# One GLA and convolution layer on eight cores: the prefix summed in PSUM from last to first, loads repaced, evictions and fillers moved

**Profile.** One profiled execution on the slowest core, in us unless ns is written; L12 is line 12 of the kernel. 1 busy time (PEld: TensorE's weight loads), 2 busy tenths in 40 slices (PEclk: granted clock), 3 DMA queues, 4 the chain that ended last, 5 costly groups with the idle time before them and its releaser, 6 DMA issues.

```text
span 1474.7 us, 22658 instructions; the slowest of 8 cores (1464.9 to 1474.7 us)
## 1 busy us (share of the span) xinstructions
PE 1332.5 (90%) x7660; PEld 695.0 (47%) x7660; DVE 703.0 (48%) x1256; ACT 513.9 (35%) x1139; POOL 109.1 (7%) x208
## 2 busy tenths in 40 slices
PE   1349879997999899989999999999999999999997
PEld 0214434543455455544454555455555445555543
DVE  1346657733475777764232332882222553222387
ACT  1357647532444445441221111792111001111233
POOL 3100000001000000010122001010000001000000
PEclk9879979998999999999999999999999999999999
DMA  9933211224111102161565512823222106212122
GB/s 181 157 121 110 86 37 16 47 26 58 44 24 20 19 13 31 15 103 19 88 98 90 92 29 38 255 30 58 44 37 36 15 1 94 43 30 44 44 115 107
DMA packets 42796, 92.65 MB, mean 63 GB/s; under 512 B 5206, under 2 KB 8166, under 8 KB 42684
## 3 DMA queue, kind: packets, MB, share of 16 engines
q0 software_dynamic: 29264, 53.02, 24.7%
q1 hardware_dynamic: 13420, 38.20, 7.7%
HBM read 133.95 MB, written 10.25 MB: 98 GB/s over the span
## 4 chain that ended last, share of the span: by engine, by line
PE 71%; ACT 9%; DVE 7%; issue 6%; DMA 5%; POOL 0%; DVEq 0%; ACTq 0%; POOLq 0%; SPq 0%
PE psum L462 69%; ACT sb_arena L445 5%; DMA sb_wring<-wfm 3%; DVE sb_arena L448 3%; ACT sb_tmpB L445 2%; PE psum L465 2%; DVE sb_arena L456 1%; DMA sb_arena<-xp 1%; DVE sb_tmpB L456 1%; ACT sb_rstd L445 1%; DMA sb_wring<-w_in 1%; DVE sb_arena L459 1%; DVE sb_arena L452 1%; DVEq L170 0%; DVE sb_arena L453 0%
## 5 line engine op out<-in xcount | busy, mean ns | idle before, releaser
L462 PE MATMUL psum<-sb_arena,sb_wring 128*128 128x384 bf16 (+3 forms) x4448 | 830.3, 345 | 7.0 <-DVE sb_arena L459 2.7
L462 PEld LDWEIGHTS psum<-sb_arena,sb_wring 128*128 128x128 bf16 x4448 | 428.3, 98 | 378.5 <-issue 35.5
L462 PE MATMUL psum<-sb_wring,sb_arena 128*128 128x512 bf16 (+2 forms) x1596 | 353.6, 380 | 16.2 <-DMA sb_wring<-w_in 8.7
L445 ACT ACTIVATE sb_tmpB<-psum 128x384 f32<-128x384 f32 (+1 forms) x264 | 140.0, 531 | 598.6 <-PE psum L462 570.4
L448 DVE TENSOR_TENSOR sb_arena<-psum,sb_tmpB 128x384 bf16<-128x384 f32 (+5 forms) x254 | 148.3, 587 | 312.9 <-PE psum L462 273.2
L462 PEld LDWEIGHTS psum<-sb_wring,sb_arena 128*128 128x128 bf16 (+1 forms) x1596 | 156.2, 99 | 198.9 <-issue 24.0
L435 POOL DMA_DIRECT2D sb_wring<-wfm x140 | 75.0, 543 | 752.5 <-PE psum L462 695.8
L448 DVE TENSOR_TENSOR sb_tmpB<-psum,sb_tmpB 128x384 f32<-128x384 f32 (+2 forms) x80 | 47.8, 598 | 168.3 <-PE psum L462 166.4
L445 ACT ACTIVATE sb_arena<-sb_arena 128x1024 bf16<-128x1024 f32 (+2 forms) x67 | 67.7, 1016 | 88.7 <-DVE sb_arena L448 60.3
L448 DVE TENSOR_TENSOR sb_arena<-psum,sb_arena 128x512 f32<-128x512 f32 (+3 forms) x108 | 75.2, 696 | 38.9 <-PE psum L462 36.1
L445 ACT ACTIVATE sb_arena<-psum,sb_modT 128x128 bf16<-128x128 bf16 (+3 forms) x152 | 66.0, 510 | 52.3 <-DVE sb_modT L456 29.6
(11 more groups left out here) (93 smaller groups left out, 589.5 us busy)
## 6 DMA issues: line engine op xcount, KB each, us to landing
sb_wring<-wfm POOLq DMA_DIRECT2D x140, 256.0 KB, 8.1
sb_arena<-xm SPq DMA_DIRECT2D x32, 512.0 KB, 4.9
sb_arena<-xp SPq DMA_DIRECT2D x16, 512.0 KB, 14.2
ym<-sb_arena SPq DMA_DIRECT2D x16, 512.0 KB, 2.7
sb_wring<-w_ffn_out POOLq DMA_DIRECT2D x22, 256.0 KB, 4.4
sb_wring<-w_in POOLq DMA_DIRECT2D x16, 256.0 KB, 11.7
sb_wring<-w_mod POOLq DMA_DIRECT2D x16, 256.0 KB, 11.6
sb_wring<-w_o POOLq DMA_DIRECT2D x8, 256.0 KB, 4.8
```

The lines of the kernel that those rows point to most:

```text
L445: return P.op("act", lambda e: e.activation(out=out, in_=in_, func=func, **kw), reads=reads, writes=writes)
L462: return P.op("pe", lambda e: e.matmul(out, lhsT=lhsT, rhs=rhs, start=start, stop=stop), reads=reads, writes=writes)
```

**Timings so far.**

| What | Value |
|---|---|
| Time, median of 3 runs | 1478.5 us |
| Profiled execution, its own time | 1476.27 us |
| Its span on the slowest core | 1474.7 us |
| TensorE matmuls busy | 1332.5 us (90%) |
| VectorE / ScalarE busy | 703.0 us (48%) / 513.9 us (35%) |
| DMA engines' busy share, 0 to 50 us and 50 to 100 us | 0.98 and 0.77 |
| Chain of waits, piece at 64.71 us: DMA of prefix rows into the arena | 14.22 us |
| Chain of waits, piece at 347.26 us: DMA of w_in into the weight ring | 12.67 us |
| VectorE state accumulation in the prefix (L456, 128x1024 from PSUM) | 12 of 1276 ns, 15.3 us |

**Reference program.**

```python
h = rmsnorm(x, norm1_g) * (1 + sc1) + sh1          # sc1, sh1, ... = c @ w_mod + b_mod
q, k, v, g, a, cb, cc, ch, ga, gb = split(h @ w_in)
la = log_sigmoid(a @ w_alpha + b_alpha) / 16        # decay of each token, head and key channel
# gated linear attention, token by token, 4 heads of 128 x 256:
#   S_t = exp(la_t) * S_{t-1} + k_t^T v_t ;  o_t = (q_t / sqrt(128)) S_t
o = rmsnorm(o, gla_norm_g) * silu(g)
y_a = o @ w_gla_out
u = cc * ch                                         # causal convolution of width 3 over u
y_b = (cb * (u[t-2]*w0 + u[t-1]*w1 + u[t]*w2 + conv_b)) @ w_conv_out
x = x + g1 * ((sigmoid(ga) * y_a + sigmoid(gb) * y_b) @ w_o)
h = rmsnorm(x, norm2_g) * (1 + sc2) + sh2
x = x + g2 * ((silu(h @ w1) * (h @ w2)) @ w_ffn_out)
return rmsnorm(x, norm_f_g), final S, the last two rows of u
```

**Patch.**

- Prefix blocks go from last to first. The decay to the end of the prefix is carried in `nbP`, so keys of every block are scaled to the same point, and one PSUM accumulation of 16 tiles per head and half replaces four accumulations that were added in SBUF. It runs in pieces beside the last norm blocks and the gates. The transposed keys of all 16 tiles are kept, and VectorE evicts them instead of ScalarE.
- The input ring has 8 buffers (3 more for the next-to-last group). Loads of blocks 1 and 2 wait for the twelfth modulation weight, later ones for the block before them. Small constants are loaded after the norms. Prefix blocks are transposed into parts of hT. One of the two ScalarE evictions of a norm goes to VectorE in every other block.
- `mdregs` lists the ring slots of the modulation weights in their order; `wfm` takes a list of things to wait for. hTp is now three ranges of hT's columns; `xnM` counts 11 further tiles for the core's own rows.
- Five convolution steps stand between the output gates and the attention stage. ScalarE evicts both halves of the values.
- The carried states of the sample streams are scaled by their decay before the attention stage; in it, one VectorE operation per head adds the update from PSUM.
- In the merge stage, modulation and the small cache outputs are spread over all 80 steps (46 steps beside 80).

```diff
         xin, r_xin = ring("xin", U0, 4096, 4, "xin", F32)
+        xin2, r_xin2 = ring("xinB", D0 + 21504, 4096, 4, "xin", F32)
+        xin, r_xin = xin + xin2, r_xin + r_xin2
+        for s_ in (9, 11, 0):
+            xin.append(wring[:, s_:s_ + 2, :].rearrange("p a b -> p (a b)").bitcast(F32))
+            r_xin.append(Reg("xinW%d" % s_))
+            overlap(r_xin[-1], wregs[s_])
+            overlap(r_xin[-1], wregs[s_ + 1])
         xnb_, r_xnb = ring("xnb", U0, 2048, 2, "late")
...
+        xlast = [0]
         def norm_a(i, after=[]):
...
             for j, (src, R) in enumerate(tiles):
-                xi = rot("xin", 4)
-                xo = rot("xnP", NXN)
+                xi = 8 + j if i == NPB + NG - 2 else rot("xin", 8)
+                xlast[0] = xi
+                xo = rot("xnP", 16) if i < NPB else 16 + rot("xnM", 11)
                 dma("sp", xin[xi][0:R, :], src, after, [r_xin[xi]])
...
                         rr = [r_ps[b], r_modT[1], r_modT[0]]
-                        if kp % 2 == 0:
+                        if kp == 0 or (kp == 2 and i % 2):
                             act(o_, i_, AF.Identity, rr, [dregs[k]], scale=modT[:, 1, k, seq:seq + 1], bias=modT[:, 0, k, seq:seq + 1])
...
             if i < NPB:
-                return [(xp[(i * 4 + j) * 128:(i * 4 + j + 1) * 128, :], 128) for j in range(4)]
+                return [(xp[((NPB - 1 - i) * 4 + j) * 128:((NPB - 1 - i) * 4 + j + 1) * 128, :], 128) for j in range(4)]
             return [(xm[t * 128:(t + 1) * 128, :], 128) if t < NPT else (xs[:, :], 64) for t in GTILES[i - NPB]]
...
                 yield
-            ts(nbP[:, st, :], bcP[st][:, :, 511], -1.0 / 16, None, ALU.mult, None, r_bcP[st], [r_nbP[st]])
-            act(deP[:, st, :], nbP[:, st, :], AF.Exp, [r_nbP[st]], [r_deP[st]])
+            if pb == 0:
+                ts(nbP[:, st, :], bcP[st][:, :, 511], -1.0 / 16, None, ALU.mult, None, r_bcP[st], [r_nbP[st]])
+            else:
+                stt(nbP[:, st, :], bcP[st][:, :, 511], -1.0 / 16, nbP[:, 1 - st, :], ALU.mult, ALU.add, r_bcP[st] + [r_nbP[1 - st]], [r_nbP[st]])
             yield
...
-        def pre_state(pb):
+        def pre_ktm(pb):
             st = pb % 2
-            kts = []
             for t in range(4):
-                ki = rot("kdtmP", 5)
-                kts.append(ki)
+                ki = pb * 4 + t
                 b = newbank()
...
                     tr(psb(b)[:, h * 128:(h + 1) * 128], kdP[st][:, h, t * 128:(t + 1) * 128], identb[:, :], [r_kdP[st][h], r_identb], [r_ps[b]])
-                act(kdtmP[ki], psb(b)[:, 0:512], AF.Copy, [r_ps[b]], [r_kdtmP[ki]])
-                if t % 2 == 1:
-                    yield
-            bk = newbank()
-            for h in range(NH):
-                for t in range(4):
-                    mm(psf(bk)[:, h:h + 1], kdtmP[kts[t]][:, h * 128:(h + 1) * 128], onesb[:, :], t == 0, t == 3, [r_kdtmP[kts[t]], r_onesb], [r_ps[bk]])
-            if pb == 0:
-                cp(ksum[:], psf(bk)[:, 0:4], [r_ps[bk]], [r_ksum])
-            else:
-                tt(ksum[:], ksum[:], deP[:, st, :], ALU.mult, [r_ksum, r_deP[st]], [r_ksum])
-                tt(ksum[:], psf(bk)[:, 0:4], ksum[:], ALU.add, [r_ps[bk], r_ksum], [r_ksum])
+                cp(kdtmP[ki], psb(b)[:, 0:512], [r_ps[b]], [r_kdtmP[ki]])
+                yield
+        def pre_state():
+            NT = NPB * 4
+            xs_ = [xts[j // 4][j % 4][0] for j in range(NT)]
             for h in range(NH):
...
                 for hf in range(2):
-                    for t in range(4):
-                        xo = xts[pb][t][0]
-                        mm(psf(b + hf), kdtmP[kts[t]][:, h * 128:(h + 1) * 128], xnP[xo][:, hf * 512:(hf + 1) * 512], t == 0, t == 3,
-                           [r_kdtmP[kts[t]], r_xnP[xo]], [r_ps[b + hf]])
-                if pb == 0:
-                    cp(G32[h], psf2(b), [r_ps[b], r_ps[b + 1]], [r_G32[h]])
-                else:
-                    stt(G32[h], G32[h], deP[:, st, h:h + 1], psf2(b), ALU.mult, ALU.add, [r_G32[h], r_deP[st], r_ps[b], r_ps[b + 1]], [r_G32[h]])
-                yield
+                    for j in range(NT):
+                        mm(psf(b + hf), kdtmP[j][:, h * 128:(h + 1) * 128], xnP[xs_[j]][:, hf * 512:(hf + 1) * 512], j == 0, j == NT - 1,
+                           [r_kdtmP[j], r_xnP[xs_[j]]], [r_ps[b + hf]])
+                        if j % 8 == 7:
+                            yield
+                    (act(Gbf[h][:, hf * 512:(hf + 1) * 512], psf(b + hf), AF.Copy, [r_ps[b + hf]], [r_Gbf[h]]) if hf else
+                     cp(Gbf[h][:, hf * 512:(hf + 1) * 512], psf(b + hf), [r_ps[b + hf]], [r_Gbf[h]]))
+            b = newbank()
+            for h in range(NH):
+                for j in range(NT):
+                    mm(psf(b)[:, h:h + 1], kdtmP[j][:, h * 128:(h + 1) * 128], onesb[:, :], j == 0, j == NT - 1, [r_kdtmP[j], r_onesb], [r_ps[b]])
+            cp(ksum[:], psf(b)[:, 0:4], [r_ps[b]], [r_ksum])
+            yield
         def pre_final_a():
-            for h in range(NH):
-                act(Gbf[h], G32[h], AF.Copy, [r_G32[h]], [r_Gbf[h]])
             for h in range(NH):
...
                 mm(psf(b)[0:R, :], hT[:, k, c0:c0 + R], wv[k].row(hf * 512, 512), k == 0, k == KT - 1, [r_hT[k][g_], wv[k].reg], [r_ps[b]])
-            if hf == 0:
-                act(vtm[vi][0:R, 0:512], psf(b)[0:R, :], AF.Copy, [r_ps[b]], [r_vtm[vi]])
-            else:
-                cp(vtm[vi][0:R, 512:1024], psf(b)[0:R, :], [r_ps[b]], [r_vtm[vi]])
+            act(vtm[vi][0:R, hf * 512:(hf + 1) * 512], psf(b)[0:R, :], AF.Copy, [r_ps[b]], [r_vtm[vi]])
...
-        def gla_X(s):
-            X3 = Xs.rearrange("p (h v) -> p h v", h=NH)
-            tt(Xs, psum[:, 4:6, :].rearrange("p a b -> p (a b)"), s0s[s], ALU.add, [r_ps[4], r_ps[5], r_s0s[s]], [r_X])
-            for h in range(NH):
-                act(s0s[s][:, h * 256:(h + 1) * 256], X3[:, h, :], AF.Copy, [r_X, r_eb[h]], [r_s0s[s]], scale=eb[:, h, 16 + s:17 + s])
+        def gla_X(s, bks):
+            for h in range(NH):
+                stt(s0s[s][:, h * 256:(h + 1) * 256], psf(bks[h // 2])[:, (h % 2) * 256:(h % 2 + 1) * 256], eb[:, h, 16 + s:17 + s], s0s[s][:, h * 256:(h + 1) * 256],
+                    ALU.mult, ALU.add, [r_ps[bks[h // 2]], r_eb[h], r_s0s[s]], [r_s0s[s]])
             dma("sp", ss_o[s].rearrange("h p v -> p h v"), s0s[s].rearrange("p (h v) -> p h v", h=NH), [r_s0s[s]], [])
...
         run(norm_a(0))
-        setup_late()
+        dma("pool", wa[:], wa_d.rearrange("p (k c) -> p k c", c=16), [], [r_wa])
+        dma("pool", walpha[:], w_alpha[:, :], [], [r_walpha])
         run(mod_fm_gen([(0, 0, 0), (1, 1, 1)]))
...
             wk.append(u)
-        na1 = norm_a(1, [r_modT[0]])
-        next(na1)
+        NBK = NPB + NG
+        nas = [None] * NBK
+        def begin(i):
+            if i < NBK and nas[i] is None:
+                nas[i] = norm_a(i, ldafter[0])
+                next(nas[i])
+                ldafter[0] = [r_xin[xlast[0]]]
+        ldafter = [[mdregs[11]]]
+        begin(1)
+        begin(2)
         run(norm_t(0))
-        spread([(na1, 8), (pre_gate(0), 6)])
-        NBK = NPB + NG
-        for s_ in range(-1, NBK - 1):
+        cp(hT[:, :, TM:TX], hTp[0][:, :, 510:512], r_hTp[0], [r_hTh])
+        spread([(pre_gate(0), 6), (nas[1], 7)])
+        state = pre_state()
+        spread([(norm_t(1), 4), (pre_keys(0, wk), 4), (nas[2], 7)])
+        for s_ in range(0, NBK - 2):
             parts = []
+            begin(s_ + 3)
+            begin(s_ + 4)
+            parts.append((norm_t(s_ + 2), 4))
             if s_ + 3 < NBK:
-                parts.append((norm_a(s_ + 3), 8))
-            if s_ + 2 < NBK:
-                parts.append((norm_t(s_ + 2), 4))
-            if 0 <= s_ < NPB:
+                parts.append((nas[s_ + 3], 7))
+            if 0 < s_ < NPB:
                 parts.append((pre_keys(s_, wk), 4))
-            if 0 < s_ + 1 < NPB:
+            if s_ + 1 < NPB:
                 parts.append((pre_gate(s_ + 1), 6))
             if 0 <= s_ - 1 < NPB:
-                parts.append((pre_state(s_ - 1), 6))
+                parts.append((pre_ktm(s_ - 1), 4))
+            if s_ >= NPB + 1:
+                parts.append((itertools.islice(state, 5), 5))
             spread(parts)
-            if s_ == NPB - 1:
-                cp(hT[:, :, TM:TX], hTp[(NPB - 1) % 3][:, :, 510:512], r_hTp[(NPB - 1) % 3], [r_hTh])
+        setup_late()
         b = newbank()
-        ti = rot("xin", 4)
+        ti = rot("xin", 8)
         dma("sp", xin[ti][0:4, :], cc0_d[:, :], [], [r_xin[ti]])
...
         cp(prevS[:], psf(b)[:, 0:KT * 4].rearrange("p (c f) -> p c f", f=4), [r_ps[b]], [r_prevS])
-        run(gate_a())
-        run(gate_h(0))
-        wq = [wfm("q", h) for h in range(2)]
+        spread([(gate_a(), 5), (itertools.islice(state, 3), 3)])
+        spread([(gate_h(0), 5), (state, 4)])
+        wq = [wfm("q", h, [r_hT[0][1]]) for h in range(2)]
```

(55 more changed lines are left out.)

**Predicted.** Once loading is done, TensorE was taken to bound the kernel, so only its idle time could be recovered: 20 + 8 + 3 + 1 = 32 us off 1478.5, near 1447 us, with a range of 1432 to 1465.

**Effect.** The edit saved 2.4% of the run time.

The changed kernel took 1442.9 us (median), 0.9757 of the kernel before, with a 95% interval of 0.9734 to 0.9779: 35.6 us less by the medians, against 31.5 us forecast. In this and the later comparisons, executions in which one die ran at a visibly lower clock than the other are left out; for two of the experiments only two executions remain.

A forecast was written before the change was run, and what follows sets the result against it.

The forecast's parts named there:

- 20 us in the prefix: Prefix, 50 to 200 us: 20 of TensorE's 48.6 us idle recovered, through earlier row loads and the single PSUM sum.
- five convolution steps in the wait for the value weights: Before attention: TensorE waited 8.7 us for value weights; five convolution steps placed there were taken as worth 8 us.
- the value copies: Branches: waits of 7.1 and 6.4 us for VectorE's products and copies shrink by perhaps 3 us, copies going to ScalarE.
- the spread modulation: Modulation spread over more steps: another 1 us gained, called a guess.
- 10 us for earlier rows: Prefix: four more input buffers and loads two blocks ahead bring the third block's load about 10 us earlier.
- the same bytes must still arrive: Prefix loads: the reason given why not all of TensorE's 48.6 us idle is recoverable by loading earlier.
- The single PSUM sum: Prefix: saves VectorE's state read-modify-write, gives state matmuls as filler to the gate-bound stretch; another 10 us, less evictions.
- The moved evictions: Prefix: VectorE receives key and some norm evictions, counted against the PSUM sum's gain within its 10 us; not sized separately.
- missing as filler later: After the move, the five convolution steps no longer fill later waits; set against the value copies' perhaps 3 us, unsized.
- The way to the other side: Early loads collide with modulation weights, later blocks start up to 14 us late, other waits only move: about 1490 us.

**Why the prediction was right, and which of its terms were not.**

The time came out as forecast, 1442.9 us against 1447 in a range of 1432 to 1465, and for the reason given: TensorE's work was untouched (1332.5 and 1333.1 us busy) and only its idle time fell, from 142.2 to 108.3 us. But of the four terms of the sum (20 us in the prefix, 8 for five convolution steps in the wait for the value weights, 3 for the value copies, 1 for the spread modulation) only the small ones were near. The first came to 25.4 us, with 20 of them from the loads, which had been given 10; the second did not show in the time at all. That the errors, of both signs, cancelled so nearly was luck.

**The main cause is the loading of rows and weights in the prefix.** With all of the load pacing put back and everything else left as changed, the kernel took 1459.7 us: 16.8 us slower by the medians, 19.8 us by the ratios to the kernel before that was timed beside each, and the end of the prefix (its last gate matmul) came 19.9 us later (256.87 us instead of 236.96). The prefix ended 25.4 us earlier than before the change, so loading is some 20 of 25 us there and about half of the 35.6 us in all. The traces say how: with the old pacing five waits for rows of x, 30.8 us, lie in the chain of waits to 260 us, and the first modulation part ends at 48.71 us; with the new there is no such wait, and it ends at 41.46 us.

**The term that was mis-sized first: 10 us for earlier rows, because "the same bytes must still arrive".** The rows were asked for about as much earlier as forecast: the third block's at 51.9 us instead of 64.7. (Those loads wait for the second block's to land; only the second block's wait for the twelfth modulation weight itself.) But the prediction took the traffic beside them as fixed, and it was not. In the kernel before, 24 tiles of the packed weights (20 are needed in the prefix) and five of w_in had been issued by 57 us, so nine tiles were for later stages, each 512 KB in memory. The last four of them were still arriving, until 78.0 us, when the third block's rows were issued, and the first of these rows took 14.2 us to land. One small line of the diff, a dependency that holds the query weights (and with them all that is queued behind) until the core's own rows are being normalised, ends this: with that line alone the same row landed in 4.3 us. The prediction did not speak of it. The Trainium skill, "DMA: Bandwidth & Descriptors", section "Issuing engines are not separate DMA queues", says that transfers started by different engines run on the same 16 DMA engines and interleave; the trace agrees, since the weights are issued by GpSimd and the rows by SyncE, and the row's landing time fell when the weights were held.

**Holding the weights is the smaller part.** The line added alone to the kernel before gave 4.8 us (1473.8 us): with four input buffers the held weights met the core's own rows later, and 14.89 us of waiting for rows appeared at 167 us. Taken out of the changed kernel it cost 5.7 us (1448.6 us), so it is worth nearly the same with the other pacing and without. The rest of the pacing (eight buffers, the look-ahead, the order behind the modulation, the late constants) carries the other 11 to 13 us; its parts were not separated.

**The single PSUM sum: credited, and worth nothing in the end.** The prediction counted 10 us for VectorE's saved read-modify-write, and the state matmuls as filler at the gates, less the evictions that VectorE takes over. With the sum alone back in SBUF the kernel took 1440.2 us, not slower. The 12 additions cost 14.6 us of VectorE, which was not what the prefix waited for; and the state matmuls, taken out of one idle stretch, had filled another (46.03 us busy from 100 to 150 us against 37.58; 39.64 against 48.73 in the next 50). The 2.0 us by which the single sum ends the prefix earlier are lost again ahead of attention, where TensorE then waits 4.3 us for the value weights and not at all with the sum in SBUF. The moved evictions, priced as a cost, are worth 3 to 6 us: with them back on ScalarE the kernel took 1445.4 and 1446.7 us.

**The convolution steps: 8 us forecast, none measured.** They do stand in the wait for the value weights (4.3 us left of 8.7). But with the steps put back into the attention stage the kernel took 1439.9 us, not more than with the change, and TensorE was idle for as long (109.3 us against 108.3). The prediction expected a loss from the steps "missing as filler later" and set it against the value copies; that loss is small, 0.9 us more idle time in the attention stage. The larger one it did not see: with the steps moved, slots of the weight ring come free later, the merge's modulation weights go out at 627 us instead of 597.5, and TensorE waits 3.8 us for them.

**Values, states and spread modulation came out near their terms.** TensorE's idle time in the attention stage fell from 20.3 to 15.4 us, with 3 forecast, and in the merge from 5.4 to 4.2, with 1 forecast. With the convolution steps put back the two are 14.5 and 1.1 us, so the merge gains 4.3 us where the change's new wait does not stand in it. The traces show pieces: three waits around the sample tile of the attention stage (1.48, 0.66 and 1.08 us), where the carried states were added and scaled in turn, are gone, and so is a 3.4 us wait for a modulation weight in the merge. How the attention stage's part divides between ScalarE's evictions of values and the states scaled ahead was not tried.

**The way to the other side** was that early loads would delay the modulation weights. The opposite happened: the modulation ended 7 us earlier (41.46 us; 48.94 us where only the query weights were held, 42.47 us where only they were let go). Some 2 us of it are there at the fourth tile (used at 19.4 us instead of 21.6), before any row of the second block is issued in either kernel, which points to the small constants, moved to the end; the rest comes where the second block's rows ran beside the weights from 30.2 us and now start at 33.1. The two were not tried apart.

**What to carry to other kernels.**

Before pricing an earlier load, list what else is in flight at that time and for which stage: a weight ring with free slots fetches for stages far ahead, and a dependency can hold such loads, though they may then meet another load later. Filler moved from one idle stretch to another is worth the difference of the two, so both ends have to be priced, and so has what the filler frees: here slots of a ring, and with them the start of the next stage's loads. An engine that is relieved helps only if the path runs through it. When two variants differ by a few microseconds, compare busy time and idle time apart; a difference that is all busy time of the same matmuls goes with the granted clock, and waits do not explain it.

**What the runs showed of the hardware.**

The modulation weights come one tile (512 KB in memory, 256 KB in SBUF) after the other, and their pace shows how the loads share. In the kernel after (start, length, and in brackets TensorE's wait for the tile):

```profile
21.02 0.35 PE L464 MATMUL psum<-sb_cTb,sb_wring 128*128 128x3 bf16 x8 [1.25 <-DMA sb_wring<-wfm]
22.53 0.35 PE L464 MATMUL psum<-sb_cTb,sb_wring 128*128 128x3 bf16 x8 [1.16 <-DMA sb_wring<-wfm]
38.30 0.35 PE L464 MATMUL psum<-sb_cTb,sb_wring 128*128 128x3 bf16 x8 [1.51 <-DMA sb_wring<-wfm]
41.46 0.35 PE L464 MATMUL psum<-sb_cTb,sb_wring 128*128 128x3 bf16 x8 [2.80 <-DMA sb_wring<-wfm]
```

From 21 to 38 us a tile came every 0.9 to 2.3 us; the last one took 3.2 us, after the rows of the second block had been let go at 33.1 us. In the kernel before, where those rows went out at 30.2 us, the last tiles came 3.1 us apart (the last two at 45.21 and 48.26 us). The DMA engines are 0.98 busy in both kernels from 0 to 50 us, so it is the order of the loads, and not a fuller use of the engines, that brings the modulation 7 us forward.

A wait of TensorE can cost more than its length. Behind the 3.81 us wait for modulation weights, the granted clock of the kernel after stood at 0.50, the lower of its two levels (1.2 GHz), from 634.3 to 641.1 us; with the convolution steps put back there is no such wait, and the same stretch ran at 1.00 (2.4 GHz). The two stretches (length; busy us of TensorE, weight loads, VectorE, ScalarE and GpSimd with their instructions; clock; DMA share and GB/s):

```profile
634.34:641.10 6.76, 5.13 (x12) 1.65 (x13) 0.45 (x3) 0.44 (x1) 0.53 (x1) 0.50 1.05 148
634.00:641.00 7.00, 6.35 (x32) 2.73 (x30) 3.27 (x10) 2.92 (x4) 0.00 (x0) 1.00 0.21 36
```
